# Delta states, output projection and norm in one stage; query projection, memory projections and state updates in a second; softmax row sums taken by ScalarE

**Profiler page.** The page is one execution under the profiler, slowest core; times in us unless marked ns, Lnnn a source line. Parts: engine busy times, 40 slices in busy tenths (PEclk is TensorE's granted clock), DMA queues, the critical chain, the costliest instruction groups (busy, mean ns, idle before and its releaser), DMA issues.

```text
span 1733.2 us, 26865 instructions; the slowest of 8 cores (1711.9 to 1733.2 us)
## 1 busy us (share of the span) xinstructions
PE 1330.5 (77%) x9736; PEld 762.1 (44%) x9736; DVE 710.5 (41%) x1767; ACT 520.9 (30%) x1021; POOL 171.3 (10%) x202
## 2 busy tenths in 40 slices
PE   2787299986877766549536945489599999999998
PEld 1343145544656656414213434344255544555543
DVE  2344444423777731313134059956322222222255
ACT  4445423344666620000234333323211100111122
POOL 4000010003333300010220000000001000010000
PEclk9898599997555555569766966679799999999999
DMA  9953032001011013454750085564445130072022
GB/s 236 148 122 89 12 51 26 2 4 32 20 20 26 8 50 97 138 122 137 134 110 1 1 200 166 180 224 168 61 58 78 17 49 1 1 109 36 9 86 111
DMA packets 115984, 135.98 MB, mean 78 GB/s; under 512 B 20750, under 2 KB 96734, under 8 KB 113775
## 3 DMA queue, kind: packets, MB, share of 16 engines
q1 hardware_dynamic: 60047, 100.17, 19.5%
q0 software_dynamic: 55808, 34.10, 15.1%
HBM read 150.91 MB, written 18.58 MB: 98 GB/s over the span
## 4 chain that ended last, share of the span: by engine, by line
PE 63%; DVE 13%; DMA 11%; issue 6%; ACT 4%; POOL 1%; SPq 1%; DVEq 0%; ACTq 0%; POOLq 0%
PE ps L377 34%; PE ps L2291 9%; PE ps L378 5%; PE ps L1033 2%; DVE Kt_at L2072 2%; DMA ndel_s<-Sn_ds 2%; DMA xin_b<-x_p 2%; DMA u_d<-upad_bu 1%; PE ps L1289 1%; PE ps L761 1%; DMA S_ds<-sdel 1%; DVE msm_at L1951 1%; PE ps L438 1%; DVE Sn_ds L1752 1%; DVE msm_at L1929 1%
## 5 line engine op out<-in xcount | busy, mean ns | idle before, releaser
L377 PE MATMUL ps<-hT_m,wsl_m 128*128 128x512 bf16 (+1 forms) x840 | 175.3, 348 | 3.5 <-ACT zT_m L1238 3.5
L2282 DVE TENSOR_TENSOR aT_f<-ps,sgf_f 128x416 bf16<-128x416 f32 (+1 forms) x110 | 64.7, 589 | 260.1 <-PE ps L378 260.1
L2291 PE MATMUL ps<-wdn_f,aT_f 128*128 128x512 bf16 (+1 forms) x748 | 162.1, 379 | 3.4 <-DVE aT_f L2282 2.1
L377 PE MATMUL ps<-hT_m,wg_f 128*128 128x416 bf16 (+1 forms) x770 | 153.6, 340 | 13.5 <-DMA wu_f<-w_up 13.5
L2273 ACT ACTIVATE sgf_f<-ps 128x416 f32<-128x416 f32 (+1 forms) x110 | 56.7, 515 | 330.5 <-PE ps L378 330.5
L377 PE MATMUL ps<-hT_m,wu_f 128*128 128x416 bf16 (+1 forms) x770 | 153.6, 340 | 0.0
L2291 PEld LDWEIGHTS ps<-wdn_f,aT_f 128*128 128x128 bf16 (+1 forms) x748 | 71.7, 97 | 93.6 <-issue 8.8
L377 PEld LDWEIGHTS ps<-hT_m,wg_f 128*128 128x128 bf16 x770 | 75.5, 98 | 73.6 <-issue 15.4
L438 PE MATMUL ps<-idb_m,nxn_m 128*128 128x128 bf16 (+1 forms) x424 | 41.6, 258 | 83.6 <-DVE nxn_m L422 26.8
L377 PEld LDWEIGHTS ps<-hT_m,wsl_m 128*128 128x128 bf16 x840 | 71.4, 100 | 77.6 <-issue 14.0
L377 PEld LDWEIGHTS ps<-hT_m,wu_f 128*128 128x128 bf16 x770 | 75.7, 98 | 59.9 <-issue 1.4
(11 more groups left out here) (365 smaller groups left out, 2475.2 us busy)
## 6 DMA issues: line engine op xcount, KB each, us to landing
Kt_at<-cmk SPq DMA_DIRECT2D x32, 512.0 KB, 5.1
Vt_as<-cmv SPq DMA_DIRECT2D x16, 1024.0 KB, 8.7
...
xin_b<-x_p SPq DMA_DIRECT2D x16, 512.0 KB, 12.3
S_ds<-sdel SPq DMA_DIRECT2D x32, 256.0 KB, 3.1
xr_o<-x_p SPq DMA_DIRECT2D x16, 512.0 KB, 3.7
y_p<-x_x SPq DMA_DIRECT2D x16, 512.0 KB, 2.6
...
```

The lines of the kernel that those rows point to most:

```text
L377: pe.e.matmul(out, lhsT=lhs(kc), rhs=rhs(kc), start=(kc == 0), stop=False)
L2282: dve.e.tensor_tensor(out=aT[:, f, t0:t0 + n], in0=ps[2 * (q % 3) + 1][:, 0:n], in1=sgf[q % 3][:, 0:n], op=ALU.mult).then_inc(*up("dve_f", ...
L2291: ins = pe.e.matmul(ps[6 + half][:n, :], lhsT=aT[:, k, t * 128:t * 128 + n], rhs=wdn[half][:, k, :], start=(k == 0), stop=(k == 10))
```

**Timings so far.**

| | us |
|---|---|
| median of 3 runs (lowest, highest) | 1733.05 (1732.24, 1748.27) |
| the profiled execution: its time | 1734.78 |
| its slowest core, first to last instruction (span) | 1733.2 |
| the other cores' spans | 1711.9 to 1730.1 |

**Task.**

```
def gated_delta(q, k, v, g, beta, s0):       # per token, per head, state s is 128 x 128
    S = exp(g) * S (I - beta k k^T) + beta k v^T
    o = q^T S
...
y, conv_buf, sc_buf, s = parallel_mixer(rms_norm(x, norm_mix), ...)   # [conv part, delta part] @ w_out
x = x + y
x = x + memory_attend(rms_norm(x, norm_mem_q), mem_k, mem_v, w_mq, w_mo)
x = x + swiglu(rms_norm(x, norm_ffn), w_gate, w_up, w_down)
...
m = rms_norm(mem, norm_mem_kv)               # 256 memory tokens of a prompt
k = m @ w_mk ; v = m @ w_mv                  # outputs too
pr = softmax((h @ w_mq) k^T / 16)            # 4 heads of 256, over 256 memory tokens
```

**Change tried.** Nine barriers become seven; the five stages become two.

- **First new stage** (`pe_out` and its like): the first pass over the samples' states, the output projection and the norm that belonged to mq. It has the steps of mo: tile t is projected, tile t - 3 transposed, and one sample's states multiplied with k and q. The states come into four buffers `SA`, x tiles into four buffers `xr`. After the last sample (step 15) the chain of small operations runs, and the sample tile is projected in step 17. The norm's result goes to a place of its own, `h2T`.
- **Second new stage** (`pe_b` and its like): a list `UB` of 56 units: 20 groups of the query projection, 8 + 8 groups of keys and values, 20 groups of the query projection. After every third unit (`ds_of`) one sample's state update follows: mask, four matmuls, four DVE operations, a store, and a load of the state two samples on (two buffers `SB`). The memory's norm runs beside units 2 to 9.
- **Weight loads.** `w_out` is loaded at the start of the delta stage, `w_mq`'s first half in the first new stage; each half is now one DMA (`load3`) instead of eight.
- **Attention.** The exponential is taken per head (four of 256 columns) and its row sum is accumulated by the same ACT instruction; the reduction on DVE is gone.
- **Values of the samples.** Buffers of half the size (512 KB, still six).

```
 def pool_program(e):
+        pool_wo(pool)
         pool_delta(pool)
         barrier(pool, 2)
...
+    def sp_out(sp):
+        sp.e.dma_start(out=gam[:], in_=pr_d[:, PR_GMQ:PR_GMQ + 1024]).then_inc(*up16("gam", 2))
+        for t in range(NT + 1):
+            if t >= 4:
+                sp.wait_ge(*on("dve_o", "x1", t - 4))
+            sp.e.dma_start(out=xr[t % 4][:rows(t), :], in_=x_tile(t)).then_inc(*up16("xr%d" % (t % 4), t))
+            if t < NS:
+                if t >= 4:
+                    sp.wait_ge(*on("pe_ds", "kq", t - 4))
+                sp.e.dma_start(out=SA[t % 4][:], ...
...
+    def pe_out(pe):
+        pe_ds0(pe)
+        pe.wait_ge(*on("wo", 1))
+        for step in range(MOS):
+            t = mo_at(step)
+            if t is not None:
...
+                if t >= 2:
+                    pe.wait_ge(*on("dve_o", "x1", t - 2))
+                if t == NT:
+                    pe.wait_ge(*on("dve_ds", "dT"))
+                for half in range(2):
+                    mm8(pe, ps[2 + (t % 2) * 2 + half][:n, :], ...
+            t = mo_at(step - 3)
+            if t is not None:
+                norm_transpose(pe, J2 + t, rows(t))
+            if step < NS:
+                pe_ds1(pe, step)
+            if step == NS - 1:
+                pe_ds2(pe)
...
+    def dve_out(dve):
...
+            t = mo_at(step - 1)
+            if t is not None:
+                norm_mean(dve, J2 + t, rows(t))
+            if step == NS - 1:
+                dve_ds(dve)
+            t = mo_at(step - 2)
+            if t is not None:
...
+                norm_scale(dve, J2 + t, x1[:rows(t), t, :], rows(t))
...
+    UB = [("q", g) for g in range(20)]
+    for li in range(4):
+        UB.extend([("m", li * 2), ("m", li * 2 + 1)])
+        if li < 2:
+            UB.extend([("k", li * 4 + i) for i in range(4)])
+    UB.extend([("q", g) for g in range(20, 40)])
...
+    def ds_of(u):
+        return u // 3 if u % 3 == 2 and u // 3 < NS else None
...
+    def sp_b(sp):
+        sp.e.dma_start(out=gam[:], ...
+        for mt in range(2):
+            sp.e.dma_start(out=min_[mt][:], ...
+        for s in range(2):
+            sp_sload(sp, s)
+        for u, (kind, k) in enumerate(UB):
+            if kind == "m":
...
+                sp.wait_ge(*on("act_kv", "mo", k))
+                sp.e.dma_start(out=od[mt * 128:(mt + 1) * 128, half * 512:(half + 1) * 512], ...
+            s = ds_of(u)
+            if s is not None:
+                sp.wait_ge(*on("dve_ds", "Sn", s))
+                sp.e.dma_start(out=ndel_s[s * 4:(s + 1) * 4, :, :].rearrange("h d e -> d h e"), ...
+                if s + 2 < NS:
+                    sp_sload(sp, s + 2)
...
+    def pool_b(pool):
+        for li, (wd, od, half) in enumerate(KVL):
+            if li >= 2:
+                pool.wait_ge(*on("pe_kv", "w", li - 2))
+            load3(pool, wk[li % 2][:, :, :], wd, half * 512, 512, "wk%d" % (li % 2), li)
+            if li == 1:
+                pool.wait_ge(*on("dve_n", "xn", JKV + 1))
+                load3(pool, wq[1][:, :, :], w_mq, 512, 512, "wq1", 0)
...
+    def pe_b(pe):
...
+            s = ds_of(u)
+            if s is not None:
+                if s == 0:
+                    pe.wait_ge(*on("act_ds", "vt"))
+                else:
+                    pe.wait_ge(*on("dve_ds", "Sn", s - 1))
+                pe.wait_ge(*on("dve_ds", "vmask", s))
+                for h in range(4):
+                    ins = pe.e.matmul(ps[7][:, HS[h]], lhsT=ktS[:, HS[h]], rhs=vmask[s % 2][:, HS[h]], ...
...
     def act_at1(act, t):
...
-        for j in range(2):
-            ins = act.e.activation(out=ex[p][:, j * 512:(j + 1) * 512], in_=ps[2 * p + j][:, :], func=AF.Exp,
-                                   bias=msm[p][:, 3:4])
+        for h in range(4):
+            ins = act.e.activation(out=ex[p][:, h * 256:(h + 1) * 256],
+                                   in_=ps[2 * p + h // 2][:, (h % 2) * 256:(h % 2) * 256 + 256], func=AF.Exp,
+                                   bias=msm[p][:, 3:4], accum_out=msm[p][:, 4 + h:5 + h])
...
     def dve_at1(dve, t):
         dve.wait_ge(*on("act_at", "ex", t))
-        dve.e.tensor_reduce(out=m[:, 4:8], in_=ex[p][:].rearrange("p (h m) -> p h m", h=4), axis=AX.X,
-                            op=ALU.add).then_inc(*up("dve_at", "sm", t))
-        dve.wait_ge(*on("dve_at", "sm", t))
         dve.e.reciprocal(out=m[:, 8:12], in_=m[:, 4:8]).then_inc(*up("dve_at", "rc", t))
...
     def sp_values(sp):
-            sp.e.dma_start(out=Vt[s % 6][:, :, :],
-                           in_=cmv[s].rearrange("(p m) c -> p m c", m=2)).then_inc(*up16("Vt%d" % (s % 6), s))
+            sp.e.dma_start(out=Vt[k % 6][:, :],
+                           in_=cmv[k // 2].rearrange("(p m) c -> p m c", m=2)[:, k % 2, :]).then_inc(...
```

More of the change, by code:

```diff
@@ L314, in program @@
     qkf = B.t([128, 4, 2, NS], F32, "qkf")
-    S0 = [B.t([128, 4, 128], F32, "S0_%d" % i) for i in range(2)]
-    Sn = [B.t([128, 4, 128], F32, "Sn_%d" % i) for i in range(2)]
     kqS = B.t([128, NS, 4, 2], F32, "kqS")
@@ L1715, in dve_dsample, with dve_ds @@
                             op=ALU.mult).then_inc(*up("dve_ds", "prod"))
+        for step in range(MOS):
+            t = mo_at(step)
+            if t is not None:
+                n = rows(t)
+                dve.wait_ge(*on("xr%d" % (t % 4), t))
+                for half in range(2):
+                    hs = slice(half * 512, (half + 1) * 512)
+                    dve.wait_ge(*on("pe_o", "mm", t, half))
+                    ins = dve.e.tensor_tensor(out=x1[:n, t, hs], in0=ps[2 + (t % 2) * 2 + half][:n, :],
+                                              in1=xr[t % 4][:n, hs], op=ALU.add)
+                ins.then_inc(*up("dve_o", "x1", t))
+            t = mo_at(step - 1)
+            if t is not None:
+                norm_mean(dve, J2 + t, rows(t))
+            if step == NS - 1:
+                dve_ds(dve)
+            t = mo_at(step - 2)
+            if t is not None:
+                if t == 0:
+                    dve.wait_ge(*on("gam", 2))
+                norm_scale(dve, J2 + t, x1[:rows(t), t, :], rows(t))
+            t = mo_at(step - 3)
+            if t is not None and (J2 + t) % 2 == 1:
+                norm_evict_dve(dve, J2 + t, rows(t), t * 128, h2T)
+    def dve_ds(dve):
+        flat = lambda a: a[:].rearrange("p h s -> p (h s)")
+        kSv = kqS[:, :, :, 0].rearrange("p s h -> p h s")
+        qSv = kqS[:, :, :, 1].rearrange("p s h -> p h s")
         dve.wait_ge(*on("act_ds", "kq"))
@@ L1779, in dve_out @@
-    def dve_out(dve):
-        for t in range(NT + 1):
-            n = rows(t)
-            dve.wait_ge(*on("xr%d" % (t % 2), t))
-            for half in range(2):
-                hs = slice(half * 512, (half + 1) * 512)
-                dve.wait_ge(*on("pe_o", "mm", t, half))
-                ins = dve.e.tensor_tensor(out=x1[:n, t, hs], in0=ps[(t % 2) * 2 + half][:n, :],
-                                          in1=xr[t % 2][:n, hs], op=ALU.add)
-            ins.then_inc(*up("dve_o", "x1", t))
@@ new lines, in pe_b @@
+            if u in (8, 9):
+                norm_transpose(pe, JKV + u - 8, 128)
+            s = ds_of(u)
+            if s is not None:
+                if s == 0:
+                    pe.wait_ge(*on("act_ds", "vt"))
+                else:
+                    pe.wait_ge(*on("dve_ds", "Sn", s - 1))
+                pe.wait_ge(*on("dve_ds", "vmask", s))
+                for h in range(4):
+                    ins = pe.e.matmul(ps[7][:, HS[h]], lhsT=ktS[:, HS[h]], rhs=vmask[s % 2][:, HS[h]], start=True,
+                                      stop=True)
+                ins.then_inc(*up("pe_ds", "kv", s))
@@ L1897, in act_mq @@
[L1897 to L1907 removed]
+                                  in_=ps[4 + mt][:, :]).then_inc(*up("dve_kv", "v", k))
```

486 lines of the change are left out of this document (217 added, 269 removed), and 5 rows, old and new, of the table LOADS.

**Forecast.** No engine bounds all five stages: three wait for data, two leave other engines free; DVE paces attention. New stages 102 + 126 for 370.9 (-142.9), attention -19.8, delta +1.5: 1734.8 - 161.2 = 1573.6 us, range 1550 to 1604.

**After the run.** Run time went down by 8.6%.

| | before | changed |
|---|---|---|
| median time, us | 1732.64 | 1584.68 |
| ratio, 95% interval | | 0.9144 [0.9131, 0.9157] |
| profiled execution: time, span of the slowest core | 1734.78, 1733.2 | 1584.76, 1583.1 |
| spans of the other cores | 1711.9 to 1730.1 | 1566.9 to 1582.0 |

The changed kernel is 148 us faster; the forecast was 1573.6, so 11 us of the gain did not come. One of the four runs of the changed kernel took 1706.4, with the cores of one die at a mean granted clock of 0.79 in place of 0.86, and ratios and intervals leave such runs out.

The account below looks back on a forecast made before the run.

Parts of the forecast that it names:

- Data at the start ... I take +1.5, bounds 0 and +10: First new stage's start: gam, x tiles and states load beside half of w_mq; +1.5 us, bounds 0 and +10.
- The chain and the end: First new stage: sample tile starts 9 us after the last prompt tile; from its first matmul through the barrier 10.3.
- The waits: Second new stage: PE's waits at the start, for weights and for stores, together 20 us, bounds 0 and 40.
- (a): Second new stage's start: DVE waits for the first state, PE for the mask at the fifth unit; 4 to 5 us.
- (b): Second new stage: third and fourth memory weight halves come late, 2 and 7 us lost, plus 1.5 at 1.2 GHz.
- (c): Second new stage: output halves leave through one buffer, evictions wait for stores; three waits cost PE 1, 2 and 4 us.
- 1: Rival: second stage's waits mostly don't happen, 20 to 5 us, the first's 1.5 to 0; total 1557, chance 0.14.
- 2: Rival: second stage's waits are larger, stores and states late, each update costs PE 1.5 more; +24, 1598, chance 0.14.
- 3: Rival: attention gains nothing, as the keys come no faster; +19.8 us, total 1593, chance 0.07.
- 4: Rival: the delta stage pays the whole load of w_out; +15 us, total 1589, chance 0.04.
- 5: Rival: second stage's updates still run in lock step, PE standing 4.2 us a state; +51, total 1624, chance 0.04.
- 6: Rival: slower, PE stays at 1.2 GHz through both new stages; total 1763 us, chance 0.02.

Follow-up runs that it names:

- wq_late: Changed kernel with POOL asking for the first half of w_mq near the end of the first new stage, not at its start; ratio 0.9141.
- sp_order: Changed kernel with SP asking for the first four states before gam and the x tiles, w_mq's half still loaded at the start; ratio 0.9169.
- all_five: Changed kernel with w_mq's half late, memory tiles and two states early, four half buffers for memory outputs, another unit order, masks one update ahead; ratio 0.8978.
- mo_bufs: Changed kernel with two more half buffers for the memory outputs, four in all; ratio 0.9121.
- wo_late: Changed kernel with w_out loaded at the start of the first new stage, before w_mq's half, not at the delta stage's start; ratio 0.9279.
- no_upd: Changed kernel without the sixteen state updates, their loads and stores; one run, second new stage 105.7 us on the mean against 130.6.

**Why the prediction held, and where it was off.**

- **The head and the steps of the first stage** came as worked out: 4.3 for the head (637.60 - 633.30) against 4.4, and steps of 4.8 (tiles start at 693.40, 698.16 and 702.93) against 4.9, at clock 1.00. The borrowed price of mo's step carried over.
- **"Data at the start ... I take +1.5, bounds 0 and +10"** is the term of this stage that was mis-sized, and the largest single part of the 11 us: 6.7 - 1.5 = 5.2. It is 0 on the cores that come first of a pair (101.0 to 101.7, the same as with the load late) and 6.7 on the slowest core, which came second (22.4 against 15.7 with the load late). The term counted this core's own loads at one rate and took all cores as one. wq_late shows that the load of `w_mq` makes it; that the neighbour's loads are the other half is argued from who came second, not shown. One more sign of it: in sp_order cores 6 and 7 reached this stage 0.5 apart, by their own counts, and there both were slow (106.4 and 108.6).
- **The chain and the end**: 10.2 against 9, and 11.8 (731.02 to 742.78) against 10.3. The mechanism is the one described; PE at 1.2 GHz behind the chain was not in the price of the end: the sample tile's 16 matmuls take 5.9, and 3.6 in mo.
- **The second stage without waits** was worked out as 126 - 20 = 106. all_five has 104.9 with hardly a wait: rows of before at 2.4 GHz (eight-matmul groups, updates at half of the earlier trace rows) were the right prices. **The waits** were 20 in the forecast and cost 25.7 (130.6 - 104.9). (a), the start, is 5.7 on core 6 against 4 to 5, by the mechanism given (the state came after 13, against 12 to 13). (b), the weights, is 0.5 there against 9, and up to 7.2 on others. (c), the stores, is 4.6 + 2.0 + 3.2 against 1 + 2 + 4. The three aren't a sum: in mo_bufs, with the stores' waits smaller, the weights' wait is 4.6 on core 6. The step that failed is the clock behind waits, priced with 1.5 for one of them; it was 11.9 in all. Too much for (b) and too little for the clock nearly cancelled, so that the second stage came within 3.6 of its forecast is in part luck.
- **Attention**, 19.8: 19.7 on the slowest cores (135.4 to 115.7, from the stage's start to the start of the prompt's last values), 18.7 on the mean, and 19.8 (12 to 28) for the edit alone in the kernel before. What was named as late next, the keys, came at 205 GB/s.
- **Delta**, +1.5: +1.1 on the mean, its end 2.3 later between the slowest cores, and wo_late gives it back.
- **The rivals.** 1 was half there: the weights' wait was nearly gone on the slowest core, others were not. 2: stores were late, not by 24. 3: the keys came. 4: the row landed 2 later on the slowest core, not 15. 5: an update costs PE 1.09 at 2.4 GHz, and no_upd puts all that goes with it at 24.9 for sixteen. 6: clock 0.87.
